# Key and value weights loaded between the token chunks, and a late GpSimd subtraction moved behind the triangular mask

## The chip, the cores and the metric

The kernel runs on the 8 cores of one Trainium2 chip. Each core computes 128 of the 1024 rows of the output and exchanges nothing with the others. The metric is the device time of the slowest core, in microseconds (us).

## The reference, cut to what matters

One layer over 1024 tokens of width 1024, batch 1. Its weights are split into column groups; the group that this change moves is that of the shared key and value of the sparse attention (128 + 128 columns).

```python
h = rmsnorm(x, norm_mix_pre)
(g_q, g_k, g_v, g_lr, g_r, d_q, d_k, d_v, i_q, i_k, i_w) = split(h @ w_in)
gla = rmsnorm_head(chunked_gated_linear_attention(g_q, g_k, g_v, gate(g_lr))) * silu(g_r)
score = sum_h(i_w[h] * relu(i_q[h] @ i_k.T))        # indexer, rotary on i_q and i_k
sel   = top_256(score)                              # per query row
dsa   = softmax(rope(d_q) @ rope(d_k).T, over sel) @ d_v
x = x + rmsnorm(concat(gla, dsa) @ w_out)
x = x + rmsnorm(relu(rmsnorm(x) @ w_ff1) ** 2 @ w_ff2)
```

## The kernel before

**Split operands.** Nearly all products are made from fp32 operands split in two: ScalarE (ACT) makes the high part by a cast (`high(n)` at L802, `xt_hi` at L805), and VectorE (DVE) or GpSimd (POOL) makes the low part by a subtraction (`low(n)`: L1241 on DVE, L1096 on POOL; `xt_lo` at L1245). TensorE (PE) then does three matmuls for each product (`three`, L369 to L371). Weights come in chunks of 1 MB named in `CHUNKS`, in the order of the list; each has a raw slot (`RAW_SLOT`) and a slot in a ring of split weights (`SLOT`). SyncE issues every load (`load(n)`, L307), in program order, and first waits until the chunk that held the raw slot is split.

**The stages of one core.** (1) The tokens, transposed, arrive as XT0 to XT3 (two of eight blocks of the model width each). ACT casts them and squares them, DVE makes the low parts and adds up the squares (L1259, L1262), PE multiplies them with the small weights U0 (`small_projection`, L417 to L421). (2) PE transposes the result (L432) and sums the squares over the partitions (L466); DVE makes `mean_sq` (L1278), POOL raises it to -1/2 for `rstd` (L1117); from it come the indexer keys `ik_c`, normed and rotated on DVE (L1285 to L1330), while PE does the projection KD of key and value for eight token blocks (`dsa_keys(7)` to `dsa_keys(0)`, 24 matmuls each, 128x256), IQ, and the gates (`gate_pair`, L459). (3) Queries and keys of the indexer are transposed (L486, L492) and split (ACT L879, L882; DVE L1345, L1349), PE makes the logits (`indexer_logits`, L503, L504), ACT the relu (L892), DVE the weighted sum `scores` (L1359, L1364). (4) DVE finds the threshold of the 256 largest scores by a binary search of 32 steps (L1376 to L1384), on its own; meanwhile PE, ACT and POOL do the key sums of the linear attention. (5) DVE makes the mask from the threshold and from ties (L1387 to L1405), PE the attention logits; DVE adds the mask and takes the row maximum (`mask_logits`, L1411), ACT the exponentials (`softmax_exp`, L963), DVE the division (`normalise`, L1418). PE turns the probabilities (L664), makes the output of the linear attention (L676, L680) and the product with the values. (6) PE multiplies with the output weights WO0 to WO3, and (7) with the feed-forward weights (32 MB).

**What sets the order.** Each engine's program is written out by hand in the order of the code, and an engine waits in place. `link(...)` makes an engine wait for its own last instruction.

**Places that the change touches.** `CHUNKS`, `RAW_SLOT`, the loads on SyncE, `small_projection` and `dsa_keys` on PE, the place of `high("KD")`, `dsa_keys(p)` and `v_hi` (L980) on ACT, the run of `low("WO0")`, `low("WO1")`, `low("WO2")` (L1096) on POOL and behind it the silu steps (L1197 to L1202), `v_lo` (L1206), the triangular mask on `attn_m` (L1209) and `g_ms` (L1212, L1213), and on DVE the places of `low("KD")`, the squares, `low("IQ")`, `low("KG")` and `q_lo` (L1394). SyncE, before, loads in this order: U0, XT0, XT1, XT2, tables, XT3, KD, small vectors, IQ, rotary table, KG.

## Time and profile before

| | us |
|---|---|
| median of 3 runs (295.0 to 295.77) | 295.29 |
| the profiled execution's own time | 294.99 |
| span of its slowest core (core 4) | 293.1 |
| spans of the eight cores | 289.1 to 293.1 |
| PE busy / DVE busy / ACT busy / POOL busy, in the span | 263.6 / 227.7 / 176.8 / 107.4 |

Busy time is the time in which an engine has an instruction in work; it is an average over stages with different limits. A row of the order in time reads: start, duration, engine, line, operation, output <- inputs, shapes, count; in brackets the engine's idle time before it and what ended that.

### The profile page before, as it was taken

What the parts mean: (1) busy time and instruction counts of PE and PEld (TensorE: products, weight loads), DVE (VectorE), ACT (ScalarE), POOL (GpSimd) and SP (SyncE); (2) the same over time, 40 slices, a digit from 0 to 9 for tenths busy, and PEclk for the clock granted to TensorE, in tenths of its full rate; (3) what the DMA queues carried; (4) which work ended last, traced back from release to release, by engine and by line L of the source; (5) the groups of instructions that cost most, each with busy time, mean ns of one, the idle gap of its engine ahead of it and who ended that gap; (6) DMA issues with size and microseconds to landing.
All of it is one profiled execution on the core that took longest, in us unless ns stands there. A gap on an engine that the chain in (4) does not pass through costs nothing.

```text
span 293.1 us, 3770 instructions; the slowest of 8 cores (289.1 to 293.1 us)
## 1 busy us (share of the span) xinstructions
PE 263.6 (90%) x1452; PEld 224.3 (77%) x1452; DVE 227.7 (78%) x299; ACT 176.8 (60%) x220; POOL 107.4 (37%) x79
## 2 busy tenths in 40 slices
PE   0396799999999989999999599999999999999991
PEld 0274699999899979976478487888888888888870
DVE  0499769568999999999779664995799797887742
ACT  3698504667754624115676836784988878768810
POOL 0000054342978999699999610025000000000001
PEclk9999569999999999999999979999999999999998
DMA  6996991003065324769748683484599999999201
GB/s 143 316 339 106 330 343 66 2 0 146 0 236 195 144 86 177 234 242 309 247 157 296 228 252 145 170 261 184 169 348 314 324 321 351 344 341 345 114 0 73
DMA packets 10218, 61.54 MB, mean 210 GB/s; under 512 B 1636, under 2 KB 2008, under 8 KB 3416
## 3 DMA queue, kind: packets, MB, share of 16 engines
q1 hardware_dynamic: 10200, 61.30, 63.0%
q8 instruction: 11, 0.18, 0.2%
q14 instruction: 7, 0.06, 0.1%
HBM read 60.77 MB, written 0.52 MB: 209 GB/s over the span
## 4 chain that ended last, share of the span: by engine, by line
PE 52%; DVE 32%; ACT 7%; DMA 3%; issue 2%; POOL 2%; DVEq 0%; SPq 0%; POOLq 0%; ACTq 0%
PE ps L369 14%; DVE junk L1376 14%; PE ps L371 14%; PE ps L370 14%; DMA raw<-in_XT 3%; DVE xt_lo L1245 3%; PE ps L391 2%; DVE key L1384 2%; DVE reject L1377 2%; DVE prob L1418 2%; ACT xt_hi L805 1%; DVE scores L1364 1%; PE ps L466 1%; PE ps L742 1%; ACT prob L963 1%
## 5 line engine op out<-in xcount | busy, mean ns | idle before, releaser
L802 ACT CAST ring_hi<-raw 128x2048 fp32r<-128x2048 f32 (+1 forms) x32 | 59.5, 1881 | 11.5 <-DMA raw<-in_U 4.3
L1241 DVE TENSOR_TENSOR ring_lo<-raw,ring_hi 128x2048 fp32r<-128x2048 f32 (+1 forms) x23 | 51.1, 2238 | 15.4 <-ACT ring_hi L802 15.2
L369 PE MATMUL ps<-ring_hi,xt_hi 128*128 128x256 f32 (+1 forms) x152 | 45.5, 299 | 1.4 <-POOL ring_lo L1096 1.4
L370 PE MATMUL ps<-ring_lo,xt_hi 128*128 128x256 f32 (+1 forms) x152 | 44.9, 295 | 0.0
L371 PE MATMUL ps<-ring_hi,xt_lo 128*128 128x256 f32 (+1 forms) x152 | 44.8, 295 | 0.0
L1096 POOL TENSOR_TENSOR ring_lo<-raw,ring_hi 128x2048 fp32r<-128x2048 f32 x9 | 42.7, 4762 | 0.5 <-ACT ring_hi L802 0.5
L1217 POOL TENSOR_SCALAR stat<-stat 128x1 f32<-128x1 f32 x3 | 2.4, 806 | 109.0 <-ACT sq_junk L1079 85.9
L1376 DVE TENSOR_SCALAR_CACHE_REDUCE junk<-scores,key 128x1024 bf16<-128x1024 f32 x32 | 40.9, 1279 | 1.1
L1241 DVE TENSOR_TENSOR more_lo<-raw,more_hi 128x2048 fp32r<-128x2048 f32 x12 | 27.2, 2291 | 6.7 <-ACT more_hi L802 6.7
L369 PEld LDWEIGHTS ps<-ring_hi,xt_hi 128*128 128x128 f32 x152 | 30.2, 198 | 2.0 <-POOL ring_lo L1096 1.6
L370 PEld LDWEIGHTS ps<-ring_lo,xt_hi 128*128 128x128 f32 x152 | 30.2, 198 | 0.5
L371 PEld LDWEIGHTS ps<-ring_hi,xt_lo 128*128 128x128 f32 x152 | 30.2, 198 | 0.4
L802 ACT CAST more_hi<-raw 128x2048 fp32r<-128x2048 f32 x12 | 22.6, 1908 | 3.3 <-DMA raw<-in_F_5b 2.4
L420 PE MATMUL ps<-xt_hi,ring_hi 128*116 128x512 f32 x16 | 7.6, 476 | 12.3 <-ACT xt_hi L805 12.3
L1117 POOL TENSOR_TENSOR rstd<-mean_sq,half_neg 128x8 f32<-128x8 f32 x1 | 3.7, 3687 | 36.8 <-DVE mean_sq L1278 36.8
L369 PE MATMUL ps<-ring_hi,x1t_hi 128*128 128x512 f32 x40 | 16.1, 401 | 0.0
L369 PE MATMUL ps<-ak_hi,ring_hi 128*128 128x256 f32 x56 | 16.0, 285 | 0.0
L370 PE MATMUL ps<-ak_lo,ring_hi 128*128 128x256 f32 x56 | 15.8, 283 | 0.0
L371 PE MATMUL ps<-ak_hi,ring_lo 128*128 128x256 f32 x56 | 15.8, 283 | 0.0
L369 PE MATMUL ps<-ring_hi,ht_hi 128*128 128x512 f32 x40 | 15.7, 392 | 0.0
L371 PE MATMUL ps<-ring_hi,x1t_lo 128*128 128x512 f32 x40 | 15.6, 391 | 0.0
L371 PE MATMUL ps<-ring_hi,ht_lo 128*128 128x512 f32 x40 | 15.6, 390 | 0.0
(272 smaller groups left out, 665.9 us busy)
## 6 DMA issues: line engine op xcount, KB each, us to landing
raw<-in_WO SPq DMA_DIRECT2D x4, 1024.0 KB, 6.4
raw<-in_XT SPq DMA_DIRECT2D x3, 1024.0 KB, 8.3
raw<-in_XN SPq DMA_DIRECT2D x3, 1024.0 KB, 5.8
raw<-in_DQ SPq DMA_DIRECT2D x2, 1024.0 KB, 6.8
w_gr<-in_GR SPq DMA_DIRECT2D x2, 1024.0 KB, 8.6
w_gv<-in_GV SPq DMA_DIRECT2D x2, 1024.0 KB, 8.5
raw<-in_F_0a SPq DMA_DIRECT2D x2, 1024.0 KB, 11.3
raw<-in_F_0b SPq DMA_DIRECT2D x2, 1024.0 KB, 6.9
```

The source lines that it names most:

```text
L369: pe.matmul(out_ap, a_hi, b_hi, start=first, stop=False, skip_group_check=shared)
L370: pe.matmul(out_ap, a_hi, b_lo, start=False, stop=False, skip_group_check=shared)
L371: return pe.matmul(out_ap, a_lo, b_hi, start=False, stop=last, skip_group_check=shared)
L391: m = pe.matmul(ps[:, bank, :], own_t[:, k, :], w[:, i, :], start=(k == 0), stop=(k == KT - 1))
L420: pe.matmul(ps[0:U0_N, hh, :], u_hi[:, k, :], xt_hi[:, k, cols], start=(k == 0), stop=False)
L802: act.copy(split_of(n)[0], raw_of(n)).then_inc(q["w_hi"], 1)
L1096: pool.tensor_tensor(lo, raw_of(n), hi.bitcast(F32), ALU.subtract).then_inc(q["low_g"], 1)
L1241: dve.tensor_tensor(lo, raw_of(n), hi.bitcast(F32), ALU.subtract).then_inc(q["low_v"], 1)
L1245: return dve.scalar_tensor_tensor(out=dst, in0=src, scalar=scale, in1=hi.bitcast(F32), op0=ALU.mult, op1=ALU.subtract)
L1376: link(dve.tensor_scalar(junk[:], scores[:], thr, None, ALU.is_ge, ALU.add, accum_out=count[:]))
L1377: link(dve.tensor_scalar(reject[:], count[:], float(TOPK), bit, ALU.is_lt, ALU.mult))
L1384: lambda: dve.tensor_scalar(key[:], key[:], reject[:], following, ALU.bitwise_xor, ALU.bitwise_xor))
```

## The change

Five things. (a) KD is loaded right behind XT0, ahead of XT1; ACT casts it behind the squares of XT0, DVE makes its low part behind that of XT0. XT2 takes the spare raw slot that XT3 had, XT3 a common one. (b) PE does the key and value projection of the token blocks 7 to 4 in four pieces, `late_keys(0)` to `late_keys(3)`, each with the two blocks of the model width of one XT chunk: the first inside the small projection of XT1, the second ahead of the transposes L432, the third and fourth around the gates. The projections of blocks 3 to 0 each move up a place. (c) DVE adds the squares of a chunk one chunk later, makes the low part of IQ ahead of `mean_sq`, that of KG ahead of `ik_lo`, and `q_lo` ahead of the scan of the ties. (d) ACT makes `v_hi` ahead of the exponentials. (e) POOL makes the low part of WO2 only behind the triangular mask and the silu product.

```diff
-CHUNKS = ["U0", "XT0", "XT1", "XT2", "XT3", "KD", "IQ", "KG", "XN0", "DQ0", "XN1", "DQ1", "GQ", "XN2", "XN3",
+CHUNKS = ["U0", "XT0", "KD", "XT1", "XT2", "XT3", "IQ", "KG", "XN0", "DQ0", "XN1", "DQ1", "GQ", "XN2", "XN3",
@@ SyncE
-            for n in CHUNKS[:4]:
+            for n in ("U0", "XT0", "KD", "XT1", "XT2"):
                 load(n)
...
             load("XT3")
-            load("KD")
@@ TensorE
+            def late_keys(j):
+
+                if j == 0:
+                    pe.wait_ge(*low_done("KD"))
+                w_hi, w_lo = by_k("KD", KT)
+                for p in range(OWN, 3, -1):
+                    bank, side = KD_PLACE[p]
+                    cols = slice(p * P, (p + 1) * P)
+                    for k in (2 * j, 2 * j + 1):
+                        m = three(ps[:, bank, side * 256:side * 256 + 256], xt_hi[:, k, cols], xt_lo[:, k, cols],
+                                  w_hi[:, k, :], w_lo[:, k, :], k == 0 and side == 0, k == KT - 1 and side == 1, True)
+                    if j == 3:
+                        m.then_inc(q["kd_ready"], 1)
+
+            small_projection(0)
+            small_projection(1, lambda: late_keys(0))
+            small_projection(2)
+            small_projection(3).then_inc(q["u0_ready"], 1)
+            late_keys(1)
...
-            dsa_keys(7)
+            late_keys(2)
             pe.wait_ge(q["gate_w_split"], 1)
             pe.wait_ge(q["u0_lo"], 2)
             gate_pair(0)
             gate_pair(1)
+            late_keys(3)
             pe.wait_ge(q["mean_ready"], 1)
             gate_pair(2)
-            dsa_keys(6)
             full_projection("IQ", 3, q["iq_ready"])
-            dsa_keys(5)
-            dsa_keys(4)
+            pe.wait_ge(q["z_ready"], 4)
+            dsa_keys(3)
             pe.wait_ge(q["iq_nat"], 1)
             gate_pair(3)
+            dsa_keys(2)
...
-            dsa_keys(2)
+            pe.wait_ge(q["iq_t_lo"], 1)
+            dsa_keys(1)
...
             indexer_logits(0)
-            dsa_keys(1)
+            dsa_keys(0)
             indexer_logits(1)
-            dsa_keys(0)
@@ ScalarE
+            act.wait_ge(q["key_roped"], 2)
+            act.copy(v_hi[:], kv_n[:, :, P:256]).then_inc(q["v_hi_done"], 1)
             def softmax_exp(h):
...
@@ GpSimd
-            for n in ("WO0", "WO1", "WO2"):
-                low(n)
+            low("WO0")
+            low("WO1")
...
+            pool.wait_ge(q["silu_exp"], 1)
+            pool.tensor_tensor(r_val[:], r_val[:], r_neg[:], ALU.mult).then_inc(q["silu_done"], 1)
+            low("WO2")
             pool.wait_ge(q["o_sq"], 1)
```

How the instructions stand before and after, at the three places of which the prediction speaks. First DVE early in the program, from the low part of XT3 (`xt_lo`, the last token chunk) to the first use of `rstd` (`ik_c`): `sq` are the sums of squares, `ring_lo` 128x2048 is the low part of a weight chunk, `u_s` that of the small projection. Before:

```order
L1245 SCALAR_TENSOR_TENSOR xt_lo<-raw_x,w_pre,xt_hi 128x1024 x2
L1241 TENSOR_TENSOR ring_lo<-raw,ring_hi 128x2048
L1259 TENSOR_TENSOR sq_c<-sq_c,sq_d 128x1024
L1262 TENSOR_TENSOR sq<-sq,sq_c 128x1024
L1269 SCALAR_TENSOR_TENSOR gate_ws<-gate_ws,tab,gate_w_sb 116x256
L1275 TENSOR_TENSOR u_s<-ps,u_s 16x512 x2
L1278 TENSOR_SCALAR mean_sq<-ps 128x8
L1241 TENSOR_TENSOR ring_lo<-raw,ring_hi 128x2048
L1285 TENSOR_TENSOR ik_c<-ps,rstd 128x256 x2
```

And of the changed kernel, from the same low part of XT3:

```order
L1259 SCALAR_TENSOR_TENSOR xt_lo<-raw,w_pre,xt_hi 128x1024 x2
L1265 TENSOR_TENSOR sq_b<-sq_b 128x1024
L1268 TENSOR_TENSOR sq<-sq,sq_b 128x1024
L1265 TENSOR_TENSOR sq_c<-sq_c,sq_d 128x1024
L1268 TENSOR_TENSOR sq<-sq,sq_c 128x1024
L1289 SCALAR_TENSOR_TENSOR gate_ws<-gate_ws,tab,gate_w_sb 116x256
L1295 TENSOR_TENSOR u_s<-ps,u_s 16x512 x2
L1255 TENSOR_TENSOR ring_lo<-raw,ring_hi 128x2048
L1299 TENSOR_SCALAR mean_sq<-ps 128x8
L1305 TENSOR_TENSOR ik_c<-ps,rstd 128x256 x2
```

The low part of KD no longer stands behind that of XT3 (it stands behind that of XT0 now), the squares of XT2 and XT3 both do, and the low part of IQ has moved from behind `mean_sq` to ahead of it.

Second DVE between the indexer keys (`ik_d`) and the first indexer scores; `ring_lo` here is KG's low part. Before:

```order
L1330 TENSOR_TENSOR ik_d<-ik_c,ik_sq 128x16x32 x2
L1310 SCALAR_TENSOR_TENSOR gate<-ps,rstd,gate_b_sb 128x256 x4
L1345 TENSOR_TENSOR iq_s<-ps,iq_s 64x512
L1349 TENSOR_TENSOR ik_lo<-ps,ik_hi 128x512 x2
L1340 SCALAR_TENSOR_TENSOR gate<-gate,decay 128x1024
L1241 TENSOR_TENSOR ring_lo<-raw,ring_hi 128x2048
L1359 TENSOR_SCALAR scores<-relu_s,iw 128x512
```

And of the changed kernel:

```order
L1350 TENSOR_TENSOR ik_d<-ik_c,ik_sq 128x16x32 x2
L1330 SCALAR_TENSOR_TENSOR gate<-ps,rstd,gate_b_sb 128x256 x4
L1365 TENSOR_TENSOR iq_s<-ps,iq_s 64x512
L1255 TENSOR_TENSOR ring_lo<-raw,ring_hi 128x2048
L1370 TENSOR_TENSOR ik_lo<-ps,ik_hi 128x512 x2
L1360 SCALAR_TENSOR_TENSOR gate<-gate,decay 128x1024
L1379 TENSOR_SCALAR scores<-relu_s,iw 128x512
```

The low part of KG has moved from just ahead of the scores to just ahead of `ik_lo`, which the logits on PE wait for.

Third POOL in the attention stage, from the clearing of `attn_m` to `g_ms`; `ring_lo` is WO0's, WO1's and WO2's low part. Before:

```order
L1193 MEMSET attn_m 128x512
L1096 TENSOR_TENSOR ring_lo<-raw,ring_hi 128x2048 x3
L1197 TENSOR_TENSOR r_neg<-r_neg,r_log 128x512
L1199 TENSOR_TENSOR r_val<-r_val,gla_w_sb 128x512
L1202 TENSOR_TENSOR r_val<-r_val,r_neg 128x512
L1206 TENSOR_TENSOR v_lo<-kv_n,v_hi 128x1024
L1209 AFFINE_SELECT attn_m<-attn_m 128x512
L1212 TENSOR_SCALAR g_ms<-g_ms 128x4
L1213 TENSOR_TENSOR g_ms<-g_ms,half_neg 128x4
```

And of the changed kernel:

```order
L1207 MEMSET attn_m 128x512
L1110 TENSOR_TENSOR ring_lo<-raw,ring_hi 128x2048 x2
L1211 TENSOR_TENSOR r_neg<-r_neg,r_log 128x512
L1213 TENSOR_TENSOR r_val<-r_val,gla_w_sb 128x512
L1217 TENSOR_TENSOR v_lo<-kv_n,v_hi 128x1024
L1220 AFFINE_SELECT attn_m<-attn_m 128x512
L1223 TENSOR_TENSOR r_val<-r_val,r_neg 128x512
L1110 TENSOR_TENSOR ring_lo<-raw,ring_hi 128x2048
L1226 TENSOR_SCALAR g_ms<-g_ms 128x4
L1227 TENSOR_TENSOR g_ms<-g_ms,half_neg 128x4
```

One of the three low parts has moved behind the silu product `r_val<-r_val,r_neg`, which itself has moved behind `v_lo` and the triangular mask.

## Rows read from the trace of the kernel before

**Rows 1.** The page: the span, and the chain that ended last, by engine.
```profile
span 293.1 us, 3770 instructions; the slowest of 8 cores (289.1 to 293.1 us)
...
PE 52%; DVE 32%; ACT 7%; DMA 3%; issue 2%; POOL 2%; DVEq 0%; SPq 0%; POOLq 0%; ACTq 0%
```

**Rows 2.** The chain that ended last: start, length, what.
```profile
74.11 1.59 DVE scores L1369
...
132.12 1.22 DVE ties L1387
```

**Rows 3.** SyncE's load of KD: start, length; and its time to landing.
```profile
14.72 0.33 SPq L307 DMA_DIRECT2D raw<-in_KD  x1
...
DMA to landing us min/median/max: 10.9/10.9/10.9
```

**Rows 4.** ACT in order of time, 21 to 76 us.
```profile
21.94 2.17 ACT L805 ACTIVATE xt_hi<-raw_x,w_pre 128x1024 fp32r<-128x1024 f32 x2
...
65.10 1.81 ACT L892 ACTIVATE relu_s<-ps 128x512 f32<-128x512 f32 x3
```

**Rows 5.** DVE in order of time, 26 to 66 us.
```profile
26.09 2.48 DVE L1245 SCALAR_TENSOR_TENSOR xt_lo<-raw_x,w_pre,xt_hi 128x1024 fp32r<-128x1024 f32 x2
...
31.94 1.23 DVE L1262 TENSOR_TENSOR sq<-sq,sq_c 128x1024 f32<-128x1024 f32 x1
...
37.59 2.29 DVE L1241 TENSOR_TENSOR ring_lo<-raw,ring_hi 128x2048 fp32r<-128x2048 f32 x1
41.43 0.76 DVE L1285 TENSOR_TENSOR ik_c<-ps,rstd 128x256 f32<-128x256 f32 x2 [1.55 <-POOL rstd L1117]
...
50.81 1.99 DVE L1330 TENSOR_TENSOR ik_d<-ik_c,ik_sq 128x512 f32<-128x512 f32 x2
...
59.50 1.29 DVE L1349 TENSOR_TENSOR ik_lo<-ps,ik_hi 128x512 fp32r<-128x512 f32 x2 [2.56 <-ACT ik_hi L882]
...
65.73 0.49 DVE L1359 TENSOR_SCALAR scores<-relu_s,iw 128x512 f32<-128x512 f32 x1 [1.61 <-ACT relu_s L892]
```

**Rows 6.** POOL in order of time: the power for rstd.
```profile
37.71 3.69 POOL L1117 TENSOR_TENSOR rstd<-mean_sq,half_neg 128x8 f32<-128x8 f32 x1 [36.82 <-DVE mean_sq L1278]
```

**Rows 7.** PE in order of time: the transposes of the indexer keys.
```profile
58.24 1.03 PE L492 MATMUL ps<-tab,ik_d 128*128 128x128 f32 x8
```

**Rows 8.** Windows: busy of PE, PEld, DVE, ACT, POOL (instructions), clock, DMA.
```profile
37.40:42.30 4.90, 4.90 (x24) 4.90 (x25) 3.32 (x6) 0.00 (x0) 4.30 (x4) 0.50 0.96 362
42.30:50.00 7.70, 7.70 (x65) 7.70 (x65) 7.39 (x17) 1.71 (x4) 2.31 (x2) 0.99 0.37 127
```

**Rows 9.** DVE in order of time, 146 to 171 us.
```profile
146.00 2.77 DVE L1405 TENSOR_TENSOR scores<-scores,cap_sb 128x1024 f32<-128x1024 f32 x1
...
153.13 5.21 DVE L1418 TENSOR_SCALAR prob<-prob,p_inv 128x1024 f32<-128x1024 f32 x1
158.26 1.21 DVE L1411 CUSTOM_DVE_ANT_0 prob<-ps,scores 128x1024 f32<-128x1024 f32 x1
...
162.82 0.76 DVE L1418 TENSOR_SCALAR prob<-prob,p_inv 128x1024 f32<-128x1024 f32 x1
...
167.94 2.29 DVE L1241 TENSOR_TENSOR ring_lo<-raw,ring_hi 128x2048 fp32r<-128x2048 f32 x1 [0.89 <-ACT ring_hi L802]
```

**Rows 10.** POOL in order of time, 143 to 168 us.
```profile
143.17 14.61 POOL L1096 TENSOR_TENSOR ring_lo<-raw,ring_hi 128x2048 fp32r<-128x2048 f32 x3
...
164.66 2.37 POOL L1206 TENSOR_TENSOR v_lo<-kv_n,v_hi 128x1024 fp32r<-128x1024 f32 x1
```

**Rows 11.** ACT in order of time, 151 to 163 us.
```profile
151.67 1.13 ACT L963 ACTIVATE prob<-prob,p_bias 128x1024 f32<-128x1024 f32 x1
...
155.94 1.04 ACT L980 CAST v_hi<-kv_n 128x1024 fp32r<-128x1024 f32 x1
```

**Rows 12.** PE in order of time: behind `q_lo`, and the linear attention's output.
```profile
139.93 1.55 PE L391 MATMUL ps<-w_gv,own_t 128*128 128x512 f32 x3 [0.86 <-DVE q_lo L1394]
...
167.69 1.20 PE L676 MATMUL ps<-v_own,attn_m 128*128 128x128 f32 x8 [2.30 <-POOL attn_m L1209]
```

More of the change, by code:

```diff
@@ L96 @@
 FF_RAW_SLOTS = (0, 1, 4, 3, 2, 5)
-RAW_SLOT = {"XT3": RAW_X, "XN3": RAW_GATE}
-for _i, _n in enumerate(n for n in CHUNKS[:FF_FIRST] if n not in ("XT3", "XN3")):
+RAW_SLOT = {"XT2": RAW_X, "XN3": RAW_GATE}
+for _i, _n in enumerate(n for n in CHUNKS[:FF_FIRST] if n not in ("XT2", "XN3")):
     RAW_SLOT[_n] = _i % RAW_SLOTS
@@ L322, in _ @@
             load("KG")
-            free("XT3")
+            free("XT2")
             sp.dma_start(cap[:], t_in["cap"]).then_inc(q["cap_in"], 16)
@@ L405, in _, with small_projection @@
             u_hi, u_lo = by_k("U0", KT)
-            def small_projection(j):
+            def small_projection(j, between=None):
                 pe.wait_ge(q["w_hi"], INDEX[f"XT{j}"] + 1)
@@ L411, in small_projection @@
                     if part:
+                        if between is not None:
+                            between()
                         pe.wait_ge(*low_done(f"XT{j}"))
@@ L422, in small_projection @@
                 return m
-            for j in range(4):
-                m = small_projection(j)
-            m.then_inc(q["u0_ready"], 1)
+            def late_keys(j):
[15 more added lines that the diff above has]
+            late_keys(1)
             pe.wait_ge(q["tab_in"], 16)
@@ L816, in _ @@
                     act.activation(squares[2 * j + i], raw_of(n)[:, i * S:(i + 1) * S], ACT.Square).then_inc(q["squared_act"], 1)
+                if j == 0:
+                    high("KD")
             act.wait_ge(q["gate_w_in"], 16)
             act.copy(gate_ws[:], gate_w2[:]).then_inc(q["gate_w_hi"], 1)
-            high("KD")
             act.wait_ge(q["u0_ready"], 1)
@@ L833, in dsa_keys @@
                 scaled(kv_n[:, p, :], ps[:, bank, side * 256:side * 256 + 256], rstd[:, p:p + 1]).then_inc(q["kd_evac"], 1)
-            dsa_keys(7)
-            dsa_keys(6)
+            for p in (7, 6, 5, 4):
+                dsa_keys(p)
             act.wait_ge(q["iq_ready"], 1)
@@ L875, in _ @@
             gate_ln(0)
-            dsa_keys(5)
-            dsa_keys(4)
             act.wait_ge(q["iq_t_ready"], 1)
@@ L978, in _ @@
             softmax_exp(1)
-            act.wait_ge(q["key_roped"], 2)
-            act.copy(v_hi[:], kv_n[:, :, P:256]).then_inc(q["v_hi_done"], 1)
             softmax_exp(2)
@@ L1246, in scaled_low, with add_squares @@
                                                 op1=ALU.subtract)
+            def add_squares(j):
+                dve.wait_ge(q["squared_act"], 2 * j + 2)
+                m = dve.tensor_tensor(squares[2 * j], squares[2 * j], squares[2 * j + 1], ALU.add)
+                if j:
+                    link(m)
+                    m = dve.tensor_tensor(squares[0], squares[0], squares[2 * j], ALU.add)
+                if j < 3:
+                    link(m)
+                return m
             low("U0")
@@ L1255, in _ @@
                 m.then_inc(q["low_v"], 1)
-                if j == 3:
+                if j == 0:
                     low("KD")
-                dve.wait_ge(q["squared_act"], 2 * j + 2)
-                m = dve.tensor_tensor(squares[2 * j], squares[2 * j], squares[2 * j + 1], ALU.add)
-                if j:
-                    link(m)
-                    m = dve.tensor_tensor(squares[0], squares[0], squares[2 * j], ALU.add)
-                if j < 3:
-                    link(m)
-            m.then_inc(q["squared"], 1)
+                else:
+                    add_squares(j - 1)
+            add_squares(3).then_inc(q["squared"], 1)
             dve.wait_ge(q["tab_in"], 16)
@@ L1276, in _ @@
                                   ALU.subtract).then_inc(q["u0_lo"], 1)
+            low("IQ")
             dve.wait_ge(q["sums_used"], 1)
             dve.tensor_scalar(mean_sq[:], ps[:, 2, 0:NB], 1.0 / D, EPS, ALU.mult, ALU.add).then_inc(q["mean_ready"], 1)
-            low("IQ")
             dve.wait_ge(q["rstd_ready"], 1)
@@ L1345, in _ @@
             dve.tensor_tensor(iq_s[64:P, :], ps[64:P, 0, :], iq_s[64:P, :].bitcast(F32), ALU.subtract).then_inc(q["iq_t_lo"], 1)
+            low("KG")
             for hh in range(2):
@@ L1351, in _ @@
             log_gates(0)
-            low("KG")
             for j in range(2 * IDX_HEADS):
@@ L1388, in _ @@
             dve.tensor_scalar(scores[:], scores[:], thr, None, ALU.is_lt, ALU.add, accum_out=count[:])
+            dve.wait_ge(q["q_hi_done"], 1)
+            dve.tensor_tensor(q_lo[:], ps[:, 2, :].rearrange("p (h s) -> p h s", h=4), q_hi[:].bitcast(F32),
+                              ALU.subtract).then_inc(q["q_lo_done"], 1)
             link(dve.tensor_tensor_scan(run[:], ties[:], ties[:], 0.0, ALU.add, ALU.min))
```

8 lines of the change are left out of this document (removed).

## The prediction, made before the changed kernel was run

> **What bounds the kernel now.** I read the page first for the shares, then the chain that ended last, in order of time, and then each engine's instructions around the places that move. The chain is PE for 52% and DVE for 32% of the span of 293.1 us [rows 1]. In order of time it has three parts. Up to 74.11 us it changes engines often and ends in DVE's last operation on the scores. From 75.7 to 132.12 us it is DVE's binary search, which waits for nobody and whose length nothing here changes [rows 2]. After it come the mask, the softmax, the output weights and the feed-forward part on PE. So a gain must come from one of two places: the 74 us ahead of the search, or the stretch from 132 us to the product with the output weights. What stands behind each place should then move along with it: loads there are issued when slots come free, not at a fixed time.
>
> The reader should see one pattern twice. An instruction with two inputs in SBUF on DVE and one on POOL do not run side by side. POOL's power for `rstd` takes 3.69 us from 37.71 us [rows 6]; DVE's low part of IQ runs from 37.59 to 39.88 us [rows 5], so some 1.5 us are the power's own. DVE's division of one head takes 5.21 us, a later one 0.76 us [rows 9]; the long one ends at 158.34 us, just behind POOL's three low parts at 157.78 us [rows 10].
>
> **The first part, step by step** (times from the start of the span).
>
> *Loads.* KD takes the place of XT1 in the queue and XT3 the last place, where KD was: issued at 14.72 us, landed 10.9 us later, at 25.6 us [rows 3]. ACT begins XT3's high part then, instead of at 21.94 us [rows 4], and ends it at 27.8. DVE has by then done the low parts of KD (2.3), XT1, XT2 and three of the sums of squares; it is not later than ACT. XT3's low part (2.48) ends at 30.3 us, against 28.6 before [rows 5]: 1.7 us late.
>
> *Up to rstd.* Behind it on DVE stand four sums of squares, each 1.23 [rows 5], to 35.2; gate weights and the low rows of the small projection, 1.8 together by estimate from the gap between 33.17 and 37.59 in the same rows, to 37.0; the low part of IQ, 2.29, to 39.3; `mean_sq`, 0.2, to 39.5. Then the power alone, 1.5, gives 41.0 us, where `ik_c` began at 41.43 [rows 5, 6]: 0.4 us earlier. Here the new order of IQ and `mean_sq` pays for the late XT3. If the power still took 3.69, it would be 43.2, and 1.8 us late.
>
> *PE.* A KD projection has 24 matmuls of this size: 24 took 4.90 us at a clock of 0.50 (1.2 GHz); at 0.99 (2.4 GHz) 65 took 7.70, so 24 take 2.84 [rows 8]. PE now does the first piece of 24 while it waits for XT2 and XT3, and the others up to the end of the gates. That is 4 x 2.84 = 11.4 us taken out of the stretch between `rstd` and the indexer, where PE came late: `ik_d` was ready at 52.80 us [rows 5], but its transposes began at 58.24 [rows 7]. Two blocks (3 and 2) are still ahead of them: I put the fourth gate value at 47.4 on DVE (its 11.4 us from `ik_c` to the end of `ik_d` move by 0.4), and then 2.84 + 0.2 + 2.84 gives 53.3, the query transposes 0.4, so 53.7 instead of 58.24.
>
> *From there to the scores.* ACT's copies follow as before; DVE is free for `ik_lo` only when KG's low part (2.29) is done, about 57.4; `ik_lo` 1.29 gives 58.7, against 60.79 before [rows 5]. The logits start then. Before, ACT took up the first relu only at 65.10 [rows 4], as it stood behind blocks 3 and 2 and the gates' absolute value and exponential; these now run while DVE does KG. First relu 59.2, first score 59.8 instead of 65.73: 5.9 us. Of that the second half of the logits gives back about 1.1, since PE does a block (2.84) between the halves and was ahead of ACT before but is not now. Search and all that hangs on it start **4.8 us** earlier. The bounds: 2.5 (the power still at 3.69, plus half a microsecond of landing) and 6.0 (nothing given back).
>
> **The second part**, told in the time of the rows, as if 4.8 us had been taken off already. `q_lo` comes 4.5 us earlier (scan, three small operations and the ties' last one now stand behind it), but PE had waited for it for 0.9 us only [rows 12]; it is worth 0.9 at most, up to the values of the linear attention. The mask's last operation (146.00, 2.77) waits for POOL's first low part and ends at 148.8 as before [rows 9]. ACT starts the silu 0.5 earlier, but `v_hi`, 1.04, now stands ahead of the first exponential: 152.2 instead of 151.67 [rows 11]. The division of head 0 is then asked for at 153.6 instead of 153.13; POOL is done with its second low part at 153.2 (14.61 for three, 4.87 each [rows 10]) and is in the short silu sum, 1.2 long. So the division ends near 155.1 instead of 158.34: 3.2 us. The maxima of heads 2 and 3 follow (the second of the pair as late as PE's logits let it, 158.4, against 161.0): 2.6 us.
>
> Here part of it is lost again. `v_lo` (2.37, was at 164.66 [rows 10]) now starts at the last maximum, exactly where the divisions 1 to 3 stand on DVE, and each must wait its turn with `v_lo`, the triangular mask and the silu product. I get 164.0 for the last division, against 163.58 [rows 9], so the turning of the probabilities does not start earlier. But the triangular mask is then done: PE's wait of 2.30 us ahead of 167.69 [rows 12] goes, and the output of the linear attention starts at 165.5: 2.2 us. What is late next is WO2's low part: it begins at about 164 and ends at 168.7; DVE's low part of WO3, which stood at 167.94 [rows 9], waits for it and ends 0.7 late, and behind it stands the third of the probabilities' low parts, and `g_ms` on POOL. PE reaches that 2.2 us early, and WO3's lateness eats nothing more if `o_gla` is ready 2.3 us earlier, as I count it. **2.3 us**, with bounds of 0 (the wait moves to WO3 and `g_ms`) and 3.5 (DVE gets its turn ahead of `v_lo`, and PE's clock, which fell after the wait, stays up).
>
> **The sum.** 4.8 + 2.3 = 7.1 us off the profiled execution's own 294.99: 287.9; the median is 0.3 above it (295.29), so **288.2**. If both terms are at their bounds, 2.5 + 0 and 6.0 + 3.5: 292.8 and 285.8.
>
> **A rule weighed.** The rows show the division waiting for POOL from 153.13 to 157.78 [rows 9, 10]. The Trainium skill, "SBUF — State Buffer", section "Who interferes with whom", says that a DVE instruction in a two-port mode or with two SBUF inputs, and a POOL instruction that reads SBUF, exclude each other for the whole instruction, and that the one that starts first wins. That rule speaks against this change: a low part of WO2 that has moved is 4.6 us of exclusion moved, not removed. By the rule strictly applied at the new place, DVE's WO3 low part and the low parts behind it would be held for the whole of it; the rival below prices that from rows.
>
> **The rivals.** (1) *The tail gives nothing.* WO2's low part begins later than I count (behind the silu product, each of whose inputs waits for a division), ends at 171, and the WO3 low part, 2.29, and `g_ms`, 1.2, follow: `o_gla` at 175, as before. For it: POOL has four instructions that DVE can hold up. Against: DVE has only three divisions to set against them, 0.76 each. Time: 295.3 - 4.8 = 290.5. (2) *The head gives half.* XT3 lands later than 25.6, since the small vectors used to share its end, or the power is held up by another DVE instruction: 2.5 + 2.3 = 4.8, time 290.5. (3) *Slower: PE's clock.* The new order gives PE a pause of about 1.4 us between XT0 and XT1, since the latter now waits for its load. If PE is held at 0.50 [rows 8] from the start to the indexer, its work of some 60 matmuls of 512 columns and 96 of 256 up to `rstd` and the gates does not fit: u0 would be ready at 39 instead of 31 us, then two further blocks at 4.90 and the squares' sums put `rstd` at 50: 9 us late, of which the indexer wait of 5.4 no longer shelters any. It decides from the point where u0 is ready later than 35. Time: 295.3 + 5 - 2.3 = 298. Against it: the clock rose to 0.99 once 24 such matmuls had run back to back [rows 8], and the added matmuls fill PE's pauses. A rule bears on that: the Trainium skill, "TensorE: Matmul & The Clock Gate", "Part 4: PE-mode transpose", says that transposes do not count as work for the clock; the rows neither show nor deny it: the clock was still 0.50 from 37.40 on [rows 8], right behind transposes and one-column sums. (4) *The change moves KD, but the indexer is bound otherwise*: all within 0.3% of 295.3.
>
> **How the numbers follow.** Forecast 0.58 (its own range 286.8 to 290.0), rival 1 0.14, rival 2 0.14, rival 3 0.08, rival 4 0.06. The forecast and rivals 1 and 2 are faster by over 0.3% (0.9 us, about what a measurement tells from no change): 0.86; rival 4: 0.05 same and 0.01 slower; with rival 3 slower 0.09. The range takes in rivals 1 and 2 with their bounds: 285.8 to 292.0.
>
> **What would show each step.** XT3's high part on ACT at 25 to 26.5 us; the power for `rstd` near 1.5 and `ik_c` near 41; indexer key transposes near 54; first relu near 59; the search starting near 71; the first division under 2 us; no PE wait ahead of the linear attention's output; WO2's low part ending ahead of 164 us of the new trace. Wrong would be: a PE clock of 0.5 between 20 and 45 us beyond what is above, a division of 2 us or more behind `v_lo` on the chain, PE waiting for `o_gla` or for WO3's low part.

## The result, and the profile after

| | before | after |
|---|---|---|
| median of 4 runs beside each other, us | 295.31 | 291.82 (291.31 to 292.32) |
| the profiled execution's own time | 294.99 | 291.44 |
| span of its slowest core | 293.1 (core 4) | 289.6 (core 5) |
| spans of its other cores | 289.1 to 292.9 | 286.5 to 289.3 |

The ratio is 0.988, with a 95% interval of 0.986 to 0.991: 3.5 us faster, where 7.1 were forecast. The time is inside the range of 285.8 to 292.0 and the sign is right, but half of the gain is missing.

The spans by core say where to look. These are the rows of the changed kernel for the core that the working was made on and for the one that is now slowest.

```profile
core 4: 286.5 us, clock 0.991
core 5: 289.6 us, clock 0.981
```

Core 4 went from 293.1 to 286.5, 6.6 us, near the forecast of 7.1, though partly by luck: its cap on the scores (defined below) came 3.8 us earlier instead of 4.8, and its tail gave 2.8 instead of 2.3. Core 5 went from 292.6 to 289.6, and it sets the time. The page of the changed kernel, its chain that ended last by engine and by line, answers to [rows 1]:

```profile
PE 57%; POOL 14%; DMA 9%; DVE 8%; ACT 6%; issue 4%; SPq 0%; DVEq 0%; POOLq 0%; ACTq 0%
PE ps L368 16%; PE ps L369 16%; PE ps L370 16%; POOL ring_lo L1110 7%; DMA raw<-in_IQ 6%; PE ps L390 5%; DMA raw<-in_XT 3%; ACT ring_hi L817 2%; DVE ring_lo L1255 2%; PE ps L629 1%; PE ps L757 1%; POOL v_lo L1217 1%; DVE prob L1431 1%; DVE more_lo L1255 1%; POOL ak L1162 1%
```

A load that was not on the chain before stands on it with 6%: that of the IQ weights. (Between 74 and 154 us this chain goes through POOL's and PE's work beside the search, where that of before went through DVE's search; the search itself takes 58.0 us from the cap on in both.) The chain in order of time, start, length and what, core 5:

```profile
15.62 2.30 DVE ring_lo L1255
17.94 18.33 DMA raw<-in_IQ
36.29 1.92 ACT ring_hi L817
...
40.88 1.67 POOL rstd L1131
42.57 0.76 DVE ik_c L1305 x2
```

DVE in order of time on core 5, against [rows 5]. The first three rows are as forecast (the squares end at 34.98, forecast 35.2; the two low rows of the small projection at 36.71, forecast 37.0). Then DVE stands idle for 1.53 us until ACT has the high part of IQ.

```profile
33.75 1.23 DVE L1268 TENSOR_TENSOR sq<-sq,sq_c 128x1024 f32<-128x1024 f32 x1
34.89 0.48 DVE L1289 SCALAR_TENSOR_TENSOR gate_ws<-gate_ws,tab,gate_w_sb 116x256 fp32r<-116x256 f32 x1
35.40 1.31 DVE L1295 TENSOR_TENSOR u_s<-ps,u_s 16x512 fp32r<-16x512 f32 x2
38.24 2.29 DVE L1255 TENSOR_TENSOR ring_lo<-raw,ring_hi 128x2048 fp32r<-128x2048 f32 x1 [1.53 <-ACT ring_hi L817]
40.56 0.17 DVE L1299 TENSOR_SCALAR mean_sq<-ps 128x8 f32<-128x8 f32 x1
42.57 0.76 DVE L1305 TENSOR_TENSOR ik_c<-ps,rstd 128x256 f32<-128x256 f32 x2 [1.84 <-POOL rstd L1131]
...
57.82 0.69 DVE L1365 TENSOR_TENSOR iq_s<-ps,iq_s 64x512 fp32r<-64x512 f32 x1 [1.42 <-ACT iq_s L893]
58.54 2.29 DVE L1255 TENSOR_TENSOR ring_lo<-raw,ring_hi 128x2048 fp32r<-128x2048 f32 x1
60.87 1.29 DVE L1370 TENSOR_TENSOR ik_lo<-ps,ik_hi 128x512 fp32r<-128x512 f32 x2
...
63.68 0.78 DVE L1379 TENSOR_SCALAR scores<-relu_s,iw 128x512 f32<-128x512 f32 x1 [0.39 <-ACT relu_s L906]
...
68.34 0.49 DVE L1379 TENSOR_SCALAR scores<-relu_s,iw 128x512 f32<-128x512 f32 x1 [1.03 <-ACT relu_s L906]
```

ACT on the same core, against [rows 4] (XT3's high part, then IQ's), and POOL's power, against [rows 6]:

```profile
25.27 2.20 ACT L820 ACTIVATE xt_hi<-raw,w_pre 128x1024 fp32r<-128x1024 f32 x2 [0.80 <-DMA raw<-in_XT]
...
36.29 1.91 ACT L817 CAST ring_hi<-raw 128x2048 fp32r<-128x2048 f32 x1 [2.58 <-DMA raw<-in_IQ]
```

```profile
40.88 1.66 POOL L1131 TENSOR_TENSOR rstd<-mean_sq,half_neg 128x8 f32<-128x8 f32 x1 [39.98 <-DVE mean_sq L1299]
```

PE on core 5, with a second loss that follows from the first: it waits 2.54 us for the fourth gate value, and then does its next block at half the clock. The first row is where the wait ends, the second the key transposes. In the windows the last three columns are the granted clock, the DMA share and GB/s.

```profile
48.98 0.39 PE L368 MATMUL ps<-ring_hi,xt_hi 128*128 128x256 f32 x1 [2.54 <-DVE gate L1330]
...
57.00 1.04 PE L508 MATMUL ps<-tab,ik_d 128*128 128x128 f32 x8
```

```profile
48.00:50.00 2.00, 1.02 (x8) 1.03 (x9) 1.97 (x5) 1.78 (x2) 2.00 (x3) 0.99 0.00 0
50.00:52.00 2.00, 2.00 (x11) 2.00 (x10) 1.97 (x3) 1.94 (x3) 1.84 (x3) 0.50 0.05 12
52.00:54.00 2.00, 2.00 (x13) 2.00 (x13) 1.93 (x3) 0.20 (x1) 0.95 (x2) 0.66 0.00 0
```

On core 4 PE waited there for 1.04 us only and kept the clock of 1.00 in all of these windows. Its key transposes stand at 53.93 (forecast 53.7), on core 5 at 57.00, against 58.24 in [rows 7]. The second loss does not come with every late `ik_c`: core 6 has it last of all, at 43.66, but PE's clock was at 0.50 from 40.0 to 43.5 us there, so PE came to the gates with work left, waited for nothing and kept 1.00; its span is 289.3.

The tail on core 5: DVE against [rows 9], then POOL against [rows 10], then PE against [rows 12].

```profile
143.80 3.81 DVE L1425 TENSOR_TENSOR scores<-scores,cap_sb 128x1024 f32<-128x1024 f32 x1
...
152.50 1.33 DVE L1438 TENSOR_SCALAR prob<-prob,p_inv 128x1024 f32<-128x1024 f32 x1
...
158.09 2.66 DVE L1438 TENSOR_SCALAR prob<-prob,p_inv 128x1024 f32<-128x1024 f32 x1
160.68 0.15 DVE L1437 RECIPROCAL p_inv<-p_sum 128x1 f32<-128x1 f32 x1
160.86 0.94 DVE L1438 TENSOR_SCALAR prob<-prob,p_inv 128x1024 f32<-128x1024 f32 x1
...
166.01 3.61 DVE L1255 TENSOR_TENSOR ring_lo<-raw,ring_hi 128x2048 fp32r<-128x2048 f32 x1 [0.89 <-ACT ring_hi L817]
```

```profile
141.99 10.06 POOL L1110 TENSOR_TENSOR ring_lo<-raw,ring_hi 128x2048 fp32r<-128x2048 f32 x2
...
157.30 2.91 POOL L1217 TENSOR_TENSOR v_lo<-kv_n,v_hi 128x1024 fp32r<-128x1024 f32 x1 [2.31 <-DVE p_bias L1433]
...
162.89 4.58 POOL L1110 TENSOR_TENSOR ring_lo<-raw,ring_hi 128x2048 fp32r<-128x2048 f32 x1
```

```profile
161.95 1.50 PE L679 MATMUL ps<-tab,prob 128*128 128x128 f32 x12 [1.18 <-DVE prob L1438]
163.28 1.06 PE L691 MATMUL ps<-v_own,attn_m 128*128 128x128 f32 x8
...
170.28 0.50 PE L368 MATMUL ps<-prob_hi,v_hi 128*128 128x512 f32 x1 [1.62 <-DVE prob_lo L1451]
```

The wait of 2.30 us ahead of the linear attention's output [rows 12] is gone, but a new one of 1.62 us stands further on: PE waits for a low part of the probabilities, which stands on DVE behind WO3's low part.

From here on "the cap" is DVE's last operation on the scores, where the search starts (L1369 before, L1389 after), and "the tail" the stretch from the cap to the first low part of the mixed output, `mix_lo`. On the slowest core of either trace the cap went from 74.11 [rows 2] to 73.21, 0.9 us; the tail from 102.9 to 100.1, 2.8 us; what follows grew by 0.2. Together 3.5 us: the head gave 0.9 of the 4.8 forecast, the tail 2.8 where 2.3 were forecast.

On the chips of the experiments most executions held two or more cores at a lower clock throughout; so the kernels are compared there by the mean span of the other cores (mean clock above 0.96; for e5 to e8 these are cores 0 to 3) over all executions, with 95% intervals for the difference on the same chip, and where the time of a single execution is given, it is one without such cores.

### The profile page after: what moved, and what is told of

Same layout as the page of the kernel before. It is cut to its first block, busy times and chain, and to the rows that moved or that the text cites. A ratio compares the mean times of both kernels' runs of the same rounds, so it can differ in the third digit from the quotient of the medians.

```text
span 289.6 us, 3770 instructions; the slowest of 8 cores (286.5 to 289.6 us)
## 1 busy us (share of the span) xinstructions
PE 259.4 (90%) x1452; PEld 220.2 (76%) x1452; DVE 229.8 (79%) x299; ACT 177.4 (61%) x220; POOL 106.1 (37%) x79
## 4 chain that ended last, share of the span: by engine, by line
PE 57%; POOL 14%; DMA 9%; DVE 8%; ACT 6%; issue 4%; SPq 0%; DVEq 0%; POOLq 0%; ACTq 0%
PE ps L368 16%; PE ps L369 16%; PE ps L370 16%; POOL ring_lo L1110 7%; DMA raw<-in_IQ 6%; PE ps L390 5%; DMA raw<-in_XT 3%; ACT ring_hi L817 2%; DVE ring_lo L1255 2%; PE ps L629 1%; PE ps L757 1%; POOL v_lo L1217 1%; DVE prob L1431 1%; DVE more_lo L1255 1%; POOL ak L1162 1%
## 5 line engine op out<-in xcount | busy, mean ns | idle before, releaser
L1255 DVE TENSOR_TENSOR ring_lo<-raw,ring_hi 128x2048 fp32r<-128x2048 f32 (+1 forms) x23 | 52.4, 2297 | 18.0 <-ACT ring_hi L817 17.9
L1396 DVE TENSOR_SCALAR_CACHE_REDUCE junk<-scores,key 128x1024 bf16<-128x1024 f32 x32 | 40.9, 1280 | 1.1
L1131 POOL TENSOR_TENSOR rstd<-mean_sq,half_neg 128x8 f32<-128x8 f32 x1 | 1.7, 1655 | 40.0 <-DVE mean_sq L1299 40.0
L368 PE MATMUL ps<-ring_hi,ht_hi 128*128 128x512 f32 x40 | 15.7, 392 | 0.0
```

The source lines that it names most:

```text
L368: pe.matmul(out_ap, a_hi, b_hi, start=first, stop=False, skip_group_check=shared)
L1255: dve.tensor_tensor(lo, raw_of(n), hi.bitcast(F32), ALU.subtract).then_inc(q["low_v"], 1)
L1396: link(dve.tensor_scalar(junk[:], scores[:], thr, None, ALU.is_ge, ALU.add, accum_out=count[:]))
```

## The experiments

Twelve runs were made, e1 to e12, in three groups of four, each group on a chip of its own beside runs of the kernel before; e5 and e12 are the changed kernel again. "Theory A" and so on are those of the expectation in question, and "late" cores are those on which IQ lands late.

### The tail alone and the head alone

```diff
# e1: before, with these three
+ ACT:  v_hi ahead of softmax_exp(0)
+ POOL: WO0, WO1; silu sum; v_lo; triangular mask; silu product; WO2
+ DVE:  q_lo ahead of the scan
# e2: after, with the same three undone
```

> The kernel before, with the three edits of the tail alone: GpSimd's third low part of the output weights behind the triangular mask, the values' high part ahead of the exponentials, the low part of the queries two operations earlier. Theory A (the tail gave what was forecast and the head fell short): on the cores where the first division took over 4 us because the values' low part held the port, the stretch from the cap on the scores to the first low part of the mixed output shortens by 2.8 us (102.8 to 100.0), on cores 2 and 7, where it took 0.75 us, by nothing; the slowest core gives 2.3 to 2.8, so 292.5 to 293.0 us. Theory B (the tail gives nothing and the 3.5 us of the change come from the head): 295.3 us, the stretch stays at 102.8.

> The changed kernel with the three edits of the tail undone, so that the head's edits stand alone. Theory A (head held back on the slowest core by the load of IQ, whose low part now stands ahead of the mean of squares): the cap starts at 70.3 to 73.2 us as in the changed kernel, the tail is back at 102.8 us, and the slowest core is the one whose IQ lands last; 294.0 to 294.8 us, a gain of 0.5 to 1.3. Theory B (the head carries all 3.5 us of the gain): 291.8 us.

Measured: before 291.5 (48 core spans), the tail alone 289.9 (1.6 less, interval 1.1 to 2.1; one execution took 293.0 beside 295.8 of before), the head alone 288.6 (2.9 less, 2.2 to 3.5; two executions took 291.5 and 291.6). The first run is at theory A's upper end, and its theory B falls. In the second, the time is that of theory B (291.8), not A's 294.0 to 294.8; but A's mechanism in the head is there (the slowest core, 1, got IQ last, at 36.7 us, and has the latest cap, 73.6), and B's other half, that the tail gives nothing, is against the first run. The two gains add up to 4.5, where the two together gave 3.7 on another chip (below); with these intervals that difference alone shows nothing. The traces show that they overlap. The tail's stretch is 102.8 to 102.9 us on the six cores of before whose first division took over 4 us, and 100.3 on the four cores of e1 that are compared; but with the head alone it is 101.0 on five cores, though the first division still takes 4.5 to 5.2, and 99.8 on the three others, the latest ones, where DVE got in ahead of POOL. (On cores 2 and 7 of before it did so too: 0.75 us for the division, a stretch of 100.0.)

Of the 1.9 us by which the five cores' tail is shorter in e2 than in before, 1.6 lie behind the start of the linear attention's output (9.3 us from there to the end of the stretch, then 7.7), where PE's clock differs. PE on core 0, behind the same wait, before and with the head alone:

```profile
166.78 1.51 PE L676 MATMUL ps<-v_own,attn_m 128*128 128x128 f32 x8 [2.29 <-POOL attn_m L1209]
168.08 1.91 PE L680 MATMUL ps<-s_in,qfull_bd 128*128 128x128 f32 x8
```

```profile
163.82 1.16 PE L691 MATMUL ps<-v_own,attn_m 128*128 128x128 f32 x8 [2.29 <-POOL attn_m L1223]
164.81 1.06 PE L695 MATMUL ps<-s_in,qfull_bd 128*128 128x128 f32 x8
```

The wait is the same, 2.29 us, and so is PE's busy time in the stretch ahead of it; behind it the clock fell to 0.50 (1.2 GHz) on all six of these cores of before and stayed at 1.00 (2.4 GHz) on all five of e2. What decides that, these runs don't show.

### The two halves of the tail

> The kernel before with one edit of the tail alone: GpSimd's third low part of the output weights behind the triangular mask, and the silu product with it. Theory A (the whole gain of the tail is that VectorE's first division is no longer held by the third low part): the first division under 2 us on all cores, the stretch from the cap to the first low part of the mixed output 100 to 100.8 us instead of 102.9, nearly all of what the tail gives in the changed kernel. Theory B (the values' high part ahead of the exponentials is needed for it, because the values' low part and the triangular mask behind it would be late): 101.5 us or more.

> The kernel before with one edit of the tail alone: ScalarE's values' high part ahead of the first exponential. With GpSimd's three low parts still in one piece the first division is still held (4.5 to 5.2 us) on the cores where GpSimd starts first, and the values' low part still waits for the third one: the first exponential 0.5 us later, the stretch from the cap to the first low part of the mixed output 102.9 us or up to 0.5 more, the mean span of the cores within 0.5 of the kernel before. If the high part was what the values' low part waited for, the stretch falls to 101 us.

Measured, WO2's low part alone: the mean is 0.4 above before (-0.1 to 0.8). The first division is short on all cores (0.75 to 1.9 us), but the stretch is 101.4 to 102.2 us on cores 0 to 3, where the changed kernel has 100.1 to 100.9 on the same chip: theory B, with one core 0.1 under its 101.5. No trace of before was taken on this chip, so how much shorter the stretch became there isn't known. The values' high part alone: 0.6 above before (0.4 to 0.9), ratio of the times 0.9995 (0.998 to 1.001), the stretch 102.7 to 102.9 with the first division at 3.6 to 4.3. Neither half alone shows a gain in the mean, where the tail alone gave 1.6. The third edit of the tail, `q_lo`, ran with neither half, so these runs don't show that the two halves by themselves make up the 1.6.

### IQ's load: its low part moved, its load moved ahead

```diff
# e3
-            low("IQ")
             dve.wait_ge(q["sums_used"], 1)
             dve.tensor_scalar(mean_sq[:], ...)
+            low("IQ")
# e4
+            load("IQ")
             for dst, name, n in ((gate_b, ...), (ik_w, ...), (ik_b, ...), (gla_w, ...)):
...
-            load("IQ")
```

> The changed kernel with one line moved: on VectorE the low part of IQ stands behind the mean of squares again. Theory A (IQ's late landing, 36.3 us on core 5, holds up the mean of squares and so the rstd): the mean of squares starts at 37.0 to 39.2 us on every core whenever IQ lands, the first multiplication by rstd at 40.6 to 41.3 on all (41.0 to 43.7 now), the cap within 1.5 us of each other on the eight cores (2.9 now), and the time falls to 289.5 to 290.8 us. Against it: the power on GpSimd meets the low part on VectorE and takes 3.69 us instead of 1.66 on some cores, which is priced in. Theory B (what the slowest core loses is PE's wait for the gates and the lowered clock after it, not the load): the cap moves by under 0.3 us, 291.8 us.

> The changed kernel with SyncE's load of IQ issued straight behind XT3's, ahead of the five small vectors, and nothing moved on VectorE. Theory A: IQ lands at 31 to 34 us instead of 31 to 37, its low part never waits for it, the mean of squares stands at 39.0 to 39.6 us on all cores, the cap at 70.3 to 71.0 us on all, and the time is 289.0 to 290.3 us. Theory B (the load does not set it): 291.8 us with IQ landing earlier and the cap where it was. [...]

Measured: means of 287.0 (e3, 30 spans) and 287.2 (e4, 26); 4.5 (4.0 to 4.9) and 4.3 (3.8 to 4.8) below before. The changed kernel did not run on this chip; it is 3.7 below before on the chip of e12 (3.3 to 4.1) and 2.6 on that of e5 (3.2 if the slower of cores 0 to 3 are counted too). So the means alone leave it open; the traces decide. One execution of e4 took 290.9, a little above what was expected, with the slowest core at 289.0. In e4 IQ landed at 27.5 to 28.9 us on all cores, earlier than the 31 to 34 expected, and the mean of squares stood at 38.6 to 39.6 on all, the cap at 69.9 to 70.9; no core is late. In e3 the mean of squares no longer waits (36.8 to 38.2 whether IQ came at 31 or at 36.6), but where the low part then gets the port ahead of the power, the latter takes 3.69 us, and `ik_c` stands at 39.7 to 42.2, a wider spread than the 40.6 to 41.3 expected. Both agree with theory A on where the load acts; theory B, by which the cap stays where it was, falls: on core 0 of e3 IQ landed at 36.6 us and the cap is at 69.9, where core 5 of the changed kernel, landed at 36.3, has 73.2.

### The dose: IQ's load later

```diff
-            load("IQ")
             sp.dma_start(rope_tab[:], ...)
             load("KG")
+            load("IQ")
```

> The changed kernel as it is, once more, on the chip of the three runs beside it, so that they can be set against it. No theory speaks of a change: 291.4 to 292.3 us where all cores have the full clock; the cores that get IQ late (17 to 18 us after issue) have their mean of squares at 40 to 41.7 us, the others (13 to 14 us) at 39.0 to 39.3.

> The changed kernel with the load of IQ issued behind the rope table and KG, so that it lands later on every core by what those two carry (1.8 MB; by the landings of the rows, 4 to 5 us). Theory A (the landing of IQ is on the path to the rstd through its low part ahead of the mean of squares): IQ lands at 35 to 41 us, the mean of squares starts 4.3 us behind the landing on all cores (the high part 1.9, the low part 2.3, 0.1), the cap moves by the same amount, and the mean span of the cores rises by 2 to 4 us over the changed kernel's 287.9. Theory B (the head is bound by VectorE's and TensorE's work, the load lies beside it): the cap moves by under 0.5 us and the mean span stays within 0.5 of 287.9.

Measured: the changed kernel again 290.0, with the late load 292.5: 2.4 us more (2.0 to 2.9). Where IQ lands at 36.4 and 37.1 us the mean of squares starts at 40.7 and 41.4; where it lands at 40.8, at 45.0 on both cores: 4.2 to 4.3 us behind the landing each time, as theory A said. Core 1 of that run, DVE:

```profile
42.73 2.29 DVE L1255 TENSOR_TENSOR ring_lo<-raw,ring_hi 128x2048 fp32r<-128x2048 f32 x1 [5.37 <-ACT ring_hi L817]
45.05 0.17 DVE L1299 TENSOR_SCALAR mean_sq<-ps 128x8 f32<-128x8 f32 x1
```

Its cap is at 78.4, 31.4 us behind `ik_c`, where the on-time cores have 29.3: PE waited 4.8 us for the gates and was at a clock of 0.50 from 51.8 to 58.6 us, and core 2 of the run is the same. There the second loss is larger than the 1.3 us of core 5 above.

### The back of the head: KG's low part where it was

```diff
-            low("KG")
             for hh in range(2):          # ik_lo
...
             log_gates(0)
+            low("KG")
```

> The changed kernel with VectorE's low part of KG behind the low parts of the indexer's keys and the first half of the gates again, where it stood before. Theory C (between the rstd and the cap VectorE's own work is the bound, since it waits for only 3.6 us of the 50 up to the cap, where it waited for 10.5 in the kernel before): the low part of the indexer's keys ends 1.9 to 2.3 us earlier, the cap does not move by more than 0.4 us. Theory D (TensorE's start of the logits is the bound, as the forecast had it, with 28.3 us from the first multiplication by rstd to the cap): the first score comes up to 0.6 us earlier, the cap with it.

Measured: 288.9, 1.1 below the changed kernel beside it (0.6 to 1.7). From `ik_c` to the cap it takes 28.4 to 29.2 us where the changed kernel's cores take 29.3, and 29.8 to 30.6 if late. DVE on core 1 of it:

```profile
56.03 1.29 DVE L1369 TENSOR_TENSOR ik_lo<-ps,ik_hi 128x512 fp32r<-128x512 f32 x2
57.23 1.21 DVE L1360 SCALAR_TENSOR_TENSOR gate<-gate,decay 128x1024 f32<-128x1024 f32 x1
58.36 2.29 DVE L1255 TENSOR_TENSOR ring_lo<-raw,ring_hi 128x2048 fp32r<-128x2048 f32 x1
60.56 0.97 DVE L1379 TENSOR_SCALAR scores<-relu_s,iw 128x512 f32<-128x512 f32 x1
```

KG's low part fills the time in which DVE would wait for the first relu, and PE goes from its block straight to the logits; in the changed kernel PE waits 0.50 us there for `ik_lo` (core 4), since KG's low part stands ahead of it. Theory D has the sign, and its 0.6 is a little short; C (no move) falls.

### Both causes taken away, and a step further

```diff
# e9: after, with IQ's load as in e4 and KG's low part as in e8
# e10: e9, and
-            (u0_s low rows, 2 x 0.65 us)
             low("IQ")
             dve.wait_ge(q["sums_used"], 1)
             dve.tensor_scalar(mean_sq[:], ...)
+            (u0_s low rows)
```

> The changed kernel with two moves: SyncE's load of IQ ahead of the five small vectors, and VectorE's low part of KG behind the first half of the gates. Theory A with D (IQ's landing at the front of the head, TensorE's logits at its back): the mean of squares at 38.6 to 39.6 us on every core, from the first multiplication by rstd to the cap 28.4 to 28.8 us, the cap at 69.2 to 70.2 us on all cores, the mean span of the cores 286.0 to 286.6 and the time 289.0 to 290.0 us. If only one of the two is a cause, its share is missing: without A's the late cores stay at a cap of 71 to 72 us, without D's the stretch stays at 29.3.

> The kernel of the run beside it, and VectorE's two low rows of the small projection (1.31 us, from PSUM) moved from ahead of IQ's low part to behind the mean of squares, into the 1.8 us in which VectorE waits for GpSimd's power. Theory C (VectorE's own work is what stands ahead of the rstd now that the load is out of the way): the mean of squares at 37.4 to 38.3 us, the wait ahead of the first multiplication by rstd falls from 1.8 to 0.5, the cap 1.0 to 1.3 us earlier, the time 288.0 to 289.0 us. Theory D (TensorE has to catch up before the logits): it waits for the low rows ahead of the gates, its fourth gate comes no earlier, and the cap moves by less than 0.4 us.

> The changed kernel as it is, for the comparison with the three runs beside it on the same chip: mean span of the undisturbed cores 287.5 to 290.0, 2.6 to 3.6 below the kernel before.

| chip of these four | mean span, us | against the changed kernel |
|---|---|---|
| before | 291.3 (136 spans) | |
| changed (e12) | 287.65 (28) | |
| e9 | 286.2 (44) | -1.5 (-1.8 to -1.1) |
| e10 | 285.2 (46) | -2.4 (-2.8 to -2.0) |

The changed kernel's two executions took 289.4, when all eight cores were within 286.4 and 287.6, and 292.3, when core 0 was at 290.4 (IQ landed there at 35.9): the first of the two was not traced, so that its cores got IQ early is not shown. e9's one took 288.7, with all cores within 285.8 and 286.8: the mean fell by 1.5, the slowest core by 3.6 against the second. The cap stands at 69.2 to 70.1 on all eight, 28.5 behind `ik_c`. Theory A with D holds: neither share is missing. e10 took 288.1 and 290.2, one inside the 288.0 to 289.0 expected and one above. In it DVE's wait ahead of `ik_c` is 0.50 and `ik_c` at 38.9 us on core 5:

```profile
36.89 0.16 DVE L1294 TENSOR_SCALAR mean_sq<-ps 128x8 f32<-128x8 f32 x1
37.08 1.31 DVE L1298 TENSOR_TENSOR u_s<-ps,u_s 16x512 fp32r<-16x512 f32 x2
38.89 0.76 DVE L1305 TENSOR_TENSOR ik_c<-ps,rstd 128x256 f32<-128x256 f32 x2 [0.50 <-POOL rstd L1131]
```

Its cap is at 67.5 there, but at 69.2 to 70.1 on cores 2 to 4, with 30.1 us from `ik_c`: on core 3 PE's clock is 0.50 from 37.5 to 40.9 us. On core 7 it is at 70.1, since the small projection ended late (PE's clock was 0.50 from 18.6 to 25.4 us) and ACT's high part of IQ stands behind it. Theory C holds where PE keeps its clock; its mean is 1.0 us below e9's (0.7 to 1.2), the lowest of all the kernels here, though one and two single executions are too few to say it of the time of the slowest core.

## Why the prediction was wrong, step by step

| step, us | forecast | core 4 | core 5 |
|---|---|---|---|
| XT3's high part starts | 25.6 | 24.69 | 25.27 |
| `mean_sq` | 39.5 | 39.0 | 40.56 |
| `ik_c` starts | 41.0 | 41.00 | 42.57 |
| key transposes | 53.7 | 53.93 | 57.00 |
| first relu | 59.2 | 60.10 | 63.04 |
| first score | 59.8 | 60.73 | 63.68 |
| cap | 69.3 | 70.27 | 73.21 |

**The step that failed** is in "Up to rstd": "the low part of IQ, 2.29, to 39.3". I put it on DVE's path ahead of `mean_sq` and took its input as there. I did not look beyond core 4: on the eight cores of the same trace IQ landed 12.3 to 17.9 us after issue. Where it landed late in the kernel before, the low part behind `mean_sq` already held `ik_c` up, but POOL's power ran beside the wait, so `ik_c` was no later than on core 4. DVE on core 1 of the kernel before, IQ landed at 36.6:

```profile
38.51 2.29 DVE L1241 TENSOR_TENSOR ring_lo<-raw,ring_hi 128x2048 fp32r<-128x2048 f32 x1 [1.43 <-ACT ring_hi L802]
40.72 0.75 DVE L1285 TENSOR_TENSOR ik_c<-ps,rstd 128x256 f32<-128x256 f32 x2
```

With the low part ahead of `mean_sq` the power comes behind the wait: IQ landed at 36.3 on core 5, 18.3 us after issue, and `ik_c` starts at 42.57. That is 1.6 us of the 3.9 that the head missed (DVE stood idle for 1.53 of them). Rival 2 named a late XT3 and another DVE instruction in front of the power; it was neither, and its 290.5 is still 1.3 below the median. Rival 1 falls with the tail's 2.8 us, rival 4 with the measured gain. Rival 3's pause came (PE waited 2.28 us ahead of XT1 on core 4, 1.4 said) and the clock fell to 0.50 at 18.3 us, but it was back at 1.00 at 21.7.

**Loads.** Right: XT3's high part came at 24.7 and 25.3, and on core 5 all DVE work up to 36.7 was within 0.3 us of the forecast.

**The power** took 1.66 on all cores, and 2.0 from `mean_sq` to `ik_c`, where 1.5 were counted; on core 4 a `mean_sq` 0.5 early made up for it. That it no longer takes 3.69 is as forecast, and the trace bears out the rule of the Trainium skill, "SBUF — State Buffer", "Who interferes with whom": it took 3.69 on cores 0, 3, 4, 5 and 7 of the kernel before, where the low part of IQ had started first, 1.66 on the three others, and 1.66 on all eight with the low part ahead of it. The third division of the tail agrees too: it took 2.66 us beside `v_lo`, and DVE's low part of WO3 3.61 beside POOL's of WO2, held for what was left of the latter when it was due. The divisions are not of the two-input kind that the prediction names first: each reads one tensor and a scalar, and took 0.75 alone and 5.21 beside POOL in the kernel before.

**PE.** The transposes came within 0.2 us of the forecast on core 4, with the clock at 1.00 from 21.7 us on. On core 5 the late `ik_c` made PE wait 2.54 us for the gates, and the clock of 0.50 behind it cost more: from `ik_c` to the cap 30.6 us instead of 29.3. That is 1.3 us of the miss. The forecast priced neither a wait of PE for the gates nor a lower clock behind one. That the clock makes the 1.3 us is read from the traces; no run changed the clock alone. The head's own edits ran together, so how its gain divides between KD's new place and the low part of IQ is not shown either.

**From there to the scores** I had 28.3 us; on-time cores took 29.3, 1.0 of the miss. The first relu came 0.9 later than forecast on core 4; KG's low part ahead of `ik_lo`, put there by the change, is most of it: put back, the stretch is 28.5. The second half of the logits gave back what was forecast.

**The tail.** In time behind the cap: first exponential at 77.8 (78.1 forecast), division 0 ends at 80.6 (81.0), last division at 88.6 (89.9), linear attention's output starts at 90.1 (91.4), WO2's low part ends at 94.3 (94.6), the stretch 100.1 (100.6). The linear attention's output came 1.3 earlier than forecast, but of that only 0.5 arrived, since PE then waited 1.62 us for the low part of the probabilities behind WO3's. The prediction had counted that WO3's lateness "eats nothing more", and it named this wait as a sign of being wrong; so the tail's sum is near by two errors that partly cancel. As a price of these edits it is too large: set on the head alone they take the stretch from 101.0 to 100.1, and on its late cores, which set the time, from 99.8 to 100.1. The forecast took the terms as independent; part of what the tail repairs, a clock that falls behind PE's wait, was already gone in the run with the head's edits alone. Why, stays open.

**The sum** was made on one core, the slowest of before. The time is a maximum over eight. Had all cores been like core 4, the fastest, its 286.5 with the 1.8 us between span and time (291.44 - 289.6) would be 288.3, by estimate, against the 287.9 forecast for the profiled execution.

## What to carry to other kernels

When an instruction is moved ahead of the critical one, its inputs come on the path with it: read the landing of its load on every core, not on the one that the profile shows first, and take the latest. A gain that is summed on one core holds only if the same core stays the slowest; whatever varies between cores and ran beside other work before must be priced at its worst once that work stands behind it. Where two terms both end in a wait of the same engine, run them apart before adding them.
